# RWKV chunk matrices stored as 128 by 64 and multiplied on quarters of the array; three moves per head pair on ScalarE instead of VectorE

## The diff under test

Only the two diagonal 64x64 blocks of each matrix are kept, one above the other: a matrix of two chunks is 128x64, the four of a pair 128x256. A product of two such matrices is two matmuls of 64x64 by 64x64, one on the quarter of the array with rows and columns 0 to 63 and one on that with rows and columns 64 to 127 (HALVES). The cross products of `unit`, `keys` and `kr`, the matmuls of `values` and `ends` and one matmul of `outputs` are cut in the same way; the transpose of R becomes matmuls with a 64x64 unit matrix. Masks lose their block condition and are 128x64. The moves of M2, Td and W2 go from VectorE to ScalarE, where each joins or precedes a move that was there, so VectorE counts 13 steps per pair instead of 16 and ScalarE 9 instead of 8. `ends` writes two PSUM banks instead of one and waits for ScalarE's KV in addition.

```diff
@@ -80,7 +80,8 @@
 CONST = {}
 _at = 0
 for _name, _n in [("ident", 128), ("iota", 128),
-                  ("incl64", 128), ("strict64", 128), ("low16", 128), ("up16", 128), ("upoff", 128),
+                  ("incl64", 128), ("in_chunk", 64), ("strict_chunk", 64), ("low16", 64), ("up16", 64), ("upoff", 64),
+                  ("unit", 64),
                   ("ind2", 2), ("incl8", 128), ("off32", 128), ("spread", 136),
                   ("cosa", 128), ("sina", 128), ("cosi", 64), ("sini", 64),
                   ("causal", 512), ("ones", 128)]:
@@ -115,10 +116,13 @@
     put("ident", np.eye(P))
     put("iota", np.broadcast_to(t, (P, P)))
     put("incl64", (s <= t) & (s // C64 == t // C64))
-    put("strict64", (s < t) & (s // C64 == t // C64))
-    put("low16", (s > t) & (s // 16 == t // 16))
-    put("up16", (s < t) & (s // 16 == t // 16))
-    put("upoff", (s < t) & (s // C64 == t // C64) & (s // 16 != t // 16))
+    s_in, t_in = s % C64, np.arange(C64)[None, :]
+    put("in_chunk", s_in <= t_in)
+    put("strict_chunk", s_in < t_in)
+    put("low16", (s_in > t_in) & (s_in // 16 == t_in // 16))
+    put("up16", (s_in < t_in) & (s_in // 16 == t_in // 16))
+    put("upoff", (s_in < t_in) & (s_in // 16 != t_in // 16))
+    put("unit", s_in == t_in)
     put("ind2", (s // 64 == np.arange(2)[None, :]))
     put("incl8", (s <= t) & (s // C8 == t // C8))
     put("off32", (s // C8 < t // C8) & (s // C32 == t // C32))
@@ -480,7 +484,7 @@
             return at_[:, flat - n:flat]
 
         (v.Wd, v.Md, v.Wo, v.R, v.W2, v.M2, v.W4, v.M4, v.M8, v.Td, v.Nt, v.KR) = (
-            take(512).rearrange("p (a b t) -> p a b t", a=2, b=TT) for n in range(12))
+            take(256).rearrange("p (a b t) -> p a b t", a=2, b=TT) for n in range(12))
         v.atok, v.khtok = (take(256).rearrange("p (a t) -> p a t", a=TT) for n in range(2))
         v.Xnv = take(256).rearrange("p (a b e) -> p a b e", a=2, b=TT)
         v.b = 4 * u
@@ -491,10 +495,11 @@
     PAIR_PE = {step: n + 1 for n, step in enumerate(
         ["turned", "unit", "keys", "square", "fourth", "kr", "eighth", "kr2", "r8", "rt", "off", "off2", "off3", "values", "ends"])}
     PAIR_DVE = {step: n + 1 for n, step in enumerate(
-        ["diag", "R", "off", "keys", "M2", "R2", "R4", "KR", "R8", "Td", "W2", "R10", "R11", "Xnv", "Yv", "AhT"])}
-    PAIR_ACT = {step: n + 1 for n, step in enumerate(["turned", "W2", "M4", "M8", "W4", "M2", "KV", "TNV"])}
-
-    BR = A(0, 4, 2 * TT * P)
+        ["diag", "R", "off", "keys", "R2", "R4", "KR", "R8", "R10", "R11", "Xnv", "Yv", "AhT"])}
+    PAIR_ACT = {step: n + 1 for n, step in enumerate(["turned", "W2", "M4", "M8", "Td", "W4", "M2", "KV", "TNV"])}
+
+    BR = A(0, 4, 2 * TT * C64)
+    HALVES = [slice(C64 * c, C64 * c + C64) for c in range(2)]
     Yv, TNV, AhT, bhtok, KV = A(3072, TT, 512), A(4096, TT, 512), A(5120, 4, T), A(6144, TT, 512), A(7168, 4, 4 * 64)
     vtok = gv
     Uu, Yy = A(16144, TT, 512), A(17168, TT, 512)
@@ -731,14 +736,15 @@
         def products(b, left, right):
             for p in range(2):
                 for tt in range(TT):
-                    o = (2 * p + tt) * P
-                    last = pe.matmul(ps[:, b, o:o + P], left[:, p, tt, :], right[:, p, tt, :], start=True, stop=True)
+                    o = (2 * p + tt) * C64
+                    for q in HALVES:
+                        last = pe.matmul(ps[q, b, o:o + C64], left[q, p, tt, :], right[q, p, tt, :], start=True, stop=True)
             return last
 
         def turned(v, i):
             if i > 1:
-                pe.wait_ge(v.ev, 16)
-                pe.wait_ge(v.ea, 8)
+                pe.wait_ge(v.ev, 13)
+                pe.wait_ge(v.ea, 9)
             for n, src in enumerate((at, bh, kh, v_)):
                 for tt in range(TT):
                     o = (2 * (n % 2) + tt) * P
@@ -747,38 +753,41 @@
 
         def cross(v, i, first, pairs_):
             for n, (left, right) in enumerate(pairs_):
-                for p in range(2):
-                    q = slice(64 * p, 64 * p + 64)
-                    for tt in range(TT):
-                        last = pe.matmul(ps[:, v.b + first + p, (2 * n + tt) * P:(2 * n + tt + 1) * P],
-                                         left[q, i, tt * P:(tt + 1) * P], right[q, i, tt * P:(tt + 1) * P],
-                                         start=True, stop=True)
+                for tt in range(TT):
+                    o = (2 * n + tt) * C64
+                    for c, half in enumerate(HALVES):
+                        t = slice(tt * P + C64 * c, tt * P + C64 * c + C64)
+                        for p, q in enumerate(HALVES):
+                            last = pe.matmul(ps[half, v.b + first + p, o:o + C64], left[q, i, t], right[q, i, t],
+                                             start=True, stop=True)
             last.then_inc(v.mm, 1)
 
         def unit(v, i):
             cross(v, i, 2, ((bt, at), (at, bt)))
 
         def keys(v, i):
-            pe.wait_ge(v.ea, 8 * (i // 2) + PAIR_ACT["turned"])
+            pe.wait_ge(v.ea, 9 * (i // 2) + PAIR_ACT["turned"])
             cross(v, i, 0, ((kt, at), (bt, rt)))
 
         def square(v, i):
-            pe.wait_ge(v.ev, 16 * (i // 2) + PAIR_DVE["off"])
+            pe.wait_ge(v.ev, 13 * (i // 2) + PAIR_DVE["off"])
             products(v.b + 2, v.Md, v.Wd)
             products(v.b + 3, v.Wd, v.Md).then_inc(v.mm, 1)
 
         def fourth(v, i):
-            pe.wait_ge(v.ev, 16 * (i // 2) + PAIR_DVE["M2"])
-            pe.wait_ge(v.ea, 8 * (i // 2) + PAIR_ACT["W2"])
+            pe.wait_ge(v.ev, 13 * (i // 2) + PAIR_DVE["keys"])
+            pe.wait_ge(v.ea, 9 * (i // 2) + PAIR_ACT["W2"])
             products(v.b, v.M2, v.R)
             products(v.b + 1, v.M2, v.W2)
             products(v.b + 2, v.W2, v.M2).then_inc(v.mm, 1)
 
         def one_head_kr(v, i, p):
-            q = slice(64 * p, 64 * p + 64)
+            q = HALVES[p]
             for tt in range(TT):
-                last = pe.matmul(ps[:, v.b + 3, (2 * p + tt) * P:(2 * p + tt + 1) * P],
-                                 kt[q, i, tt * P:(tt + 1) * P], rt[q, i, tt * P:(tt + 1) * P], start=True, stop=True)
+                o = (2 * p + tt) * C64
+                for c, half in enumerate(HALVES):
+                    t = slice(tt * P + C64 * c, tt * P + C64 * c + C64)
+                    last = pe.matmul(ps[half, v.b + 3, o:o + C64], kt[q, i, t], rt[q, i, t], start=True, stop=True)
             last.then_inc(v.mm, 1)
 
         def kr(v, i):
@@ -789,47 +798,48 @@
             one_head_kr(v, i, 1)
 
         def eighth(v, i):
-            pe.wait_ge(v.ev, 16 * (i // 2) + PAIR_DVE["R2"])
-            pe.wait_ge(v.ea, 8 * (i // 2) + PAIR_ACT["M4"])
+            pe.wait_ge(v.ev, 13 * (i // 2) + PAIR_DVE["R2"])
+            pe.wait_ge(v.ea, 9 * (i // 2) + PAIR_ACT["M4"])
             products(v.b, v.M4, v.R)
             products(v.b + 1, v.W4, v.M4).then_inc(v.mm, 1)
 
         def r8(v, i):
-            pe.wait_ge(v.ev, 16 * (i // 2) + PAIR_DVE["R4"])
-            pe.wait_ge(v.ea, 8 * (i // 2) + PAIR_ACT["M8"])
+            pe.wait_ge(v.ev, 13 * (i // 2) + PAIR_DVE["R4"])
+            pe.wait_ge(v.ea, 9 * (i // 2) + PAIR_ACT["M8"])
             products(v.b + 2, v.M8, v.R).then_inc(v.mm, 1)
 
         def r_turned(v, i):
-            pe.wait_ge(v.ev, 16 * (i // 2) + PAIR_DVE["R8"])
+            pe.wait_ge(v.ev, 13 * (i // 2) + PAIR_DVE["R8"])
             for p in range(2):
                 for tt in range(TT):
-                    o = (2 * p + tt) * P
-                    last = pe.transpose(ps[:, v.b, o:o + P], v.R[:, p, tt, :], ident)
+                    o = (2 * p + tt) * C64
+                    for q in HALVES:
+                        last = pe.matmul(ps[q, v.b, o:o + C64], v.R[q, p, tt, :], K("unit")[q], start=True, stop=True)
             last.then_inc(v.mm, 1)
 
         def off(v, i):
-            pe.wait_ge(v.ev, 16 * (i // 2) + PAIR_DVE["Td"])
+            pe.wait_ge(v.ea, 9 * (i // 2) + PAIR_ACT["Td"])
             products(v.b + 1, v.Wo, v.Td)
             products(v.b + 2, v.Td, v.Wo).then_inc(v.mm, 1)
 
         def off2(v, i):
-            pe.wait_ge(v.ev, 16 * (i // 2) + PAIR_DVE["W2"])
-            pe.wait_ge(v.ea, 8 * (i // 2) + PAIR_ACT["W4"])
+            pe.wait_ge(v.ea, 9 * (i // 2) + PAIR_ACT["W4"])
             products(v.b, v.W2, v.R)
             products(v.b + 3, v.W4, v.W2).then_inc(v.mm, 1)
 
         def off3(v, i):
-            pe.wait_ge(v.ev, 16 * (i // 2) + PAIR_DVE["R10"])
-            pe.wait_ge(v.ea, 8 * (i // 2) + PAIR_ACT["M2"])
+            pe.wait_ge(v.ev, 13 * (i // 2) + PAIR_DVE["R10"])
+            pe.wait_ge(v.ea, 9 * (i // 2) + PAIR_ACT["M2"])
             products(v.b + 1, v.M2, v.R).then_inc(v.mm, 1)
 
         def values(v, i):
             for p in range(2):
                 for tt in range(TT):
                     o = (2 * p + tt) * 64
-                    vv = vtok[:, tt, i * P + 64 * p:i * P + 64 * p + 64]
```

(77 more changed lines are left out.)

## The computation

```python
def rwkv7_scan(r, w, k, v, a, b):
    def step(S, inp):
        r_t, w_t, k_t, v_t, a_t, b_t = inp
        sa = jnp.einsum('bhij,bhj->bhi', S, a_t)
        S = S * w_t[:, :, None, :] + sa[..., None] * b_t[:, :, None, :] + v_t[..., None] * k_t[:, :, None, :]
        return S, jnp.einsum('bhij,bhj->bhi', S, r_t)
...
def even_mixer(...):
...
    y = rwkv7_scan(r_h, heads(decay, RWKV_HEADS), k_h, v_h, -kk, kk * a_h)
...
    return jnp.concatenate([gla_out, rwkv_out], -1) @ w_out
```

## Where the time went without the edit

| | |
|---|---|
| time, median of 3 | 3045.22 us |
| profiled execution, its time | 3043.57 us |
| span of the profiled execution | 3041.8 us |
| PE (matmul) busy | 2969.1 us, 98% |
| PEld (weight load) busy | 2498.6 us, 82% |
| DVE busy | 2214.9 us, 73% |
| ACT busy | 1531.5 us, 50% |
| mean granted TensorE clock | 0.982 |
| DMA, mean | 245 GB/s |

### Its profile

How to read it: one execution, slowest core, us unless ns; L and a number is a source line. 1 busy time by engine, 2 the same in 40 slices (tenths; PEclk the granted TensorE clock), 3 DMA queues, 4 the chain that set the end, 5 groups by cost and what they waited for, 6 DMA issues and landing times.

```text
span 3041.8 us, 42804 instructions
## 1 busy us (share of the span) xinstructions
PE 2969.1 (98%) x17659; PEld 2498.6 (82%) x17659; DVE 2214.9 (73%) x3433; ACT 1531.5 (50%) x1777; POOL 59.5 (2%) x92
## 2 busy tenths in 40 slices
PE   9899999999999999999999999999999899999999
PEld 7786999999888877599999988888646688888886
DVE  3844698776676667479877666667743599999998
ACT  3320445665445431144566544444121388888886
POOL 0000000000000000000000000000000000000000
PEclk9797999999999999999999999999999999999999
DMA  6002466777987743346676797873233299999997
GB/s 263 28 1 90 164 238 215 265 251 277 392 297 284 284 172 129 138 167 231 217 266 250 292 369 280 301 266 139 104 145 139 93 401 391 397 396 398 395 398 281
DMA packets 113650, 745.56 MB, mean 245 GB/s; under 512 B 9216, under 2 KB 44336, under 8 KB 50736
## 3 DMA queue, kind: packets, MB, share of 16 engines
q1 hardware_dynamic: 98576, 641.79, 56.9%
q10 hardware_dynamic: 7840, 72.11, 5.7%
q0 software_dynamic: 7040, 28.92, 2.4%
HBM read 655.23 MB, written 87.56 MB: 244 GB/s over the span
## 4 chain that ended last, share of the span: by engine, by line
PE 90%; DVE 7%; DMA 2%; ACT 1%; issue 0%; SPq 0%; ACTq 0%; DVEq 0%
PE ps L1482 21%; PE ps L1484 21%; PE ps L1483 21%; PE ps L407 8%; PE ps L392 4%; PE ps L1563 3%; PE ps L400 2%; PE ps L735 1%; PE ps L2776 1%; DMA gate_table<-arena 1%; DVE rounded L1733 1%; DVE ring_rounded L1733 1%; PE ps L3032 1%; DMA ring<-in_peer_dram 0%; PE ps L1528 0%; PE ps L2319 0%
## 5 line engine op out<-in xcount | busy, mean ns | idle before, releaser
L1482 PE MATMUL ps<-rounded 128*128 128x256 f32 (+1 forms) x2224 | 753.8, 339 | 9.5 <-DVE rounded L1733 5.9
L1483 PE MATMUL ps<-rounded 128*128 128x256 f32 (+1 forms) x2160 | 724.6, 335 | 0.0
L1484 PE MATMUL ps<-rounded 128*128 128x512 f32 (+1 forms) x2128 | 722.8, 340 | 0.0
L2966 DVE TENSOR_TENSOR rounded<-ring,rounded 128x1024 fp32r<-128x1024 f32 x420 | 486.3, 1221 | 39.7 <-ACT rounded L2961 37.4
L1482 PEld LDWEIGHTS ps<-rounded 128*128 128x128 f32 x2224 | 424.1, 191 | 54.6 <-issue 10.6
L1483 PEld LDWEIGHTS ps<-rounded 128*128 128x128 f32 x2160 | 412.0, 191 | 40.6
L1484 PEld LDWEIGHTS ps<-rounded 128*128 128x128 f32 x2128 | 405.7, 191 | 43.5
L2961 ACT CAST rounded<-ring 128x1024 fp32r<-128x1024 f32 x420 | 408.9, 1048 | 33.0 <-DMA ring<-in_moe_dram 32.9
L1852 DVE TENSOR_TENSOR rounded<-ring,rounded 128x1024 fp32r<-128x1024 f32 x256 | 313.7, 1225 | 83.9 <-ACT rounded L1671 83.6
L1671 ACT CAST rounded<-ring 128x1024 fp32r<-128x1024 f32 x256 | 268.3, 1049 | 144.5 <-PE ps L1484 128.2
L1484 PE MATMUL ps<-rounded,ring_rounded 128*128 128x256 f32 x1120 | 315.4, 282 | 0.0
(11 more groups left out here) (634 smaller groups left out, 4479.6 us busy)
## 6 DMA issues: line engine op xcount, KB each, us to landing
ring<-in_peer_dram SPq DMA_DIRECT2D x256, 1024.0 KB, 5.5
ring<-in_moe_dram SPq DMA_DIRECT2D x105, 2048.0 KB, 12.5
ring<-in_wfix_dram SPq DMA_DIRECT2D x38, 2048.0 KB, 8.1
hidden_table<-ring ACTq DMA_DIRECT2D x32, 1024.0 KB, 4.2
gate_table<-arena ACTq DMA_DIRECT2D x16, 2048.0 KB, 11.5
arena<-gate_table SPq DMA_DIRECT2D x32, 1024.0 KB, 8.2
arena<-hidden_table SPq DMA_DIRECT2D x32, 1024.0 KB, 10.3
expert_rows<-lnrow POOLq DMA_DIRECT2D x33, 512.0 KB, 7.0
```

The costliest lines, as they stand in the source:

```text
L1482: pe.matmul(dst, lh, rh, start=start, stop=False, **kw)
L1483: pe.matmul(dst, lh, rl_, start=False, stop=False, **kw)
L1484: return pe.matmul(dst, ll, rh, start=False, stop=stop, **kw)
L2966: dve.tensor_tensor(w_lo[m % NUNIT], unit_raw(m), w_hi[m % NUNIT].bitcast(F32), ALU.subtract)\
```

## Timing with the edit

Change in run time: -1.5%.

The changed kernel takes 2999.39 us, the median of 4 runs (2997.62 to 3004.02), against 3045.81 us, the median of 4 runs of the kernel before: a ratio of 0.985, 95% interval 0.9833 to 0.9867, so 40 to 51 us less. The forecast was 3012 us, 2996 to 3031.

The account below looks back on a forecast made before the run. In the chunk stage VectorE, then TensorE sets the pace; about 4, 10 and 5 us off each round give about 39 us for two, weighed down to 33 for the clock: 3012 us, range 2996 to 3031.

Parts of the forecast that it names:

- TensorE and its products: RWKV chunk matrices, products of a round: 0.94 us per product becomes 0.45 to 0.55, 24 us become 13 to 15, minus 10.
- The masks: First part of a round, paced by VectorE: halved masks and R operations, both copies gone, about 4 us less.
- Values and ends: Last 10.5 us of a round: quarter-array work and no more alternating tile shapes, minus 5 us.
- The clock: Quarter matmuls could pull the fall to 0.50 into the chunk stage, leaving 15 to 20 us saved; weighed in: minus 33.
- The danger: Chunk stage: clock falls to 0.50; if quarters also do not overlap, 3075 us; slower by over 0.3%: chance 0.06.
- That the saving reached the end: Everything behind the chunk stage follows in order, so its saving should reach the end nearly whole.

## Looking back

### Why the prediction was right, and which step of it was not

**The main cause.** The kernel became 46 us faster. The largest part, 21.8 us, came in the stretch from the first product of a round to its last, which TensorE bounds, because work on one diagonal 64x64 quarter of the array now overlaps work on the other. The rest is the masks (8.2 us), `values` and `ends` (12.2), the transposes between the rounds (0.5) and the pass behind them (1.7), by the two traces.

A quarter matmul costs 0.117 us one after the other on the same quarter and 0.058 us when its neighbours in the order are on the other quarter. The first figure is fitted: with the quarter changing after every matmul, every four and every twelve, 24 matmuls took 1.40, 1.72 and 2.44 us. A product of four full matmuls took 0.94 us; eight quarter matmuls one after the other would take 8 x 0.117 = 0.94 us, so nothing would be won; alternating they take 0.47. With the matmuls of each step sorted by quarter, and everything else of the change kept, the stretch of the second round grew from 12.99 to 19.09 us, so 6.1 of its 11.0 us of gain were lost; the remainder of the overlap, where the sorted rows meet, rests on the fit. The kernel then took 3018.0 us instead of 2999.4, some 8 us of it through a lower clock in the first round. What is hidden, the load of the weights or the multiplication, these runs do not separate. The Trainium skill, TensorEngine Tiling (Array Packing), section Tiling Modes, says that different tiles can load weights and multiply in parallel; these runs agree, with 0.058 against 0.117 us.

**TensorE and its products (right).** The forecast took 0.45 to 0.55 us for a product, from one group of eight quarter matmuls in the trace before, which took 0.39 us on all four quarters, and expected 24 us to become 13 to 15. Measured: 0.47 to 0.50 us, and 13.3 and 13.0 us. That two quarters would overlap was assumed there and not shown: the group in the trace before ran on four.

**The masks (right).** VectorE sets the pace from `unit` to `fourth`, and the forecast expected about 4 us less a round. They went from 8.83 to 5.11 and 4.38 us, with operations at 280 and 420 ns where the estimate had 0.28 and 0.42. In the kernel before, moving only the plain copies to ScalarE took them from 8.83 to 7.47 us, so the two copies made there are 1.4 us of it.

**Values and ends (right, a little small).** Forecast minus 5 us a round, measured minus 6.1. In `ends` a large part was not size at all: in the kernel before, sorted so that matmuls with 128x128 weights come first and those with 128x64 weights behind them, `ends` took 3.2 us a round instead of 5.9. The Trainium skill, TensorEngine Tiling (Array Packing), section Tiling Modes, says that a change of the tiling mode drains TensorE; this run agrees, with 1.62 instead of 2.93 us for a pair of heads when there is one such change instead of seven. What the quarters did for `values` was not tested by itself.

**The clock (this step failed: its term was far too large).** The forecast counted 39 us at full clock and gave 6 of them back for the case that quarter matmuls pull the granted clock down to 0.50 inside the stage. The stretches of products ran at 0.98 and 1.00. The clock did fall in the stage, once: it had risen to 1.00 by 142 us, TensorE then stood idle for 1.99 us while VectorE masked, and soon after its first products had begun the clock was granted at 0.50, from 145.0 to 148.3 us. The first round's masks took 5.11 us for it where the second round needed 4.38, so the term was 0.7 us and not 6. Nor did such a fall need the quarters: the kernel before with only `ends` reordered issues the same full-size matmuls up to there as the kernel before, and it shows the same fall, from 146.0 to 149.3 us, behind 2.33 us of idle time, while the profiled run of the kernel before idled for 1.08 us and stayed at 1.00. The first squares of the changed kernel, of the one with `ends` reordered, and of the kernel before, and then the windows at 0.50 of the first two:

```profile
144.45 1.59 PE L741 MATMUL ps<-arena 64*64 64x64 f32 x32 [1.99 <-DVE arena L1232]
```

```profile
145.66 3.53 PE L735 MATMUL ps<-arena 128*128 128x128 f32 x16 [2.33 <-DVE arena L1216]
```

```profile
145.57 2.05 PE L735 MATMUL ps<-arena 128*128 128x128 f32 x16 [1.08 <-DVE arena L1214]
```

```profile
145.00:148.30 3.30, 3.24 (x64) 3.05 (x60) 2.59 (x12) 0.83 (x3) 0.00 (x0) 0.50 0.02 5
```

```profile
146.00:149.30 3.30, 3.30 (x18) 3.30 (x17) 3.27 (x10) 0.08 (x1) 0.00 (x0) 0.50 0.00 0
```

The danger was real all the same: with each step sorted by quarter the clock stayed at 0.50 for 24 us of the first round, and its stretch took 27.4 us instead of 19.1. Of the 13 us between the forecast saving of 33 and the measured 46, the term for the clock is 6, the stage beyond its 39 us is 3.6, and the pass behind it 1.7; the rest is within the spread of the runs (6.4 us after, 7.6 before).

**What the forecast left out (1.7 us).** The pass behind the stage takes 32.02 us instead of 33.76. Its first matmul per head is cut into quarters too and takes 0.41 instead of 0.62 us at a clock of 0.50. There are 16 of them, 3.3 us; the whole of it does not arrive, as the chain of waits before the output projection now ends on VectorE.

**The three moves and the narrower tiles (a small part).** In the kernel before, the three moves on ScalarE alone gave 3042.6 against 3043.9 us, no measurable difference, and in the changed kernel, back on VectorE, 3000.6 us. Full-width moves and sums beside quarter matmuls gave 3002.3 us, and a stretch of 14.6 instead of 13.0 us. They are affordable because TensorE bounds the stretch: it was busy for 12.70 of 12.99 us.

**That the saving reached the end (right).** The stage and the pass behind it gave 44.4 us by the two traces, and the spans differ by 43.5.

### What to carry to other kernels

Block-diagonal products with blocks of 64 belong on the two diagonal quarters of the array, with the quarters alternating from one matmul to the next; twelve in a row on one quarter and then twelve on the other took 2.44 us for 24 matmuls, alternating 1.40. Before cutting matmuls, look whether TensorE is busy throughout the stretch and whether the moves of the other engines fit in the halved time; here two copies of 128x512 on ScalarE (1.07 us) ran just over the other pair's matmuls and held TensorE up for 0.24 us, two of 128x256 (0.65 us) did not, and VectorE's sums of 128x512 held it up for 0.58 and 0.30 us. Matmuls with weights of one shape should stand together: that reordering alone took 2.6 us off a round of `ends`.

### What the hardware showed beyond that

- TensorE overlaps quarters only among near neighbours in its order: where a row of matmuls on one quarter meets a row on the other, 0.18 us is hidden, about one and a half matmuls of 0.117 us; rows of 4, 8 and 12 fit the same two numbers.
- The two diagonal quarters write to the same PSUM bank here, each to its own 64 partitions, and overlap all the same (0.058 us a matmul).
- A clock at 0.50 need not rise under quarter matmuls that leave no gap: with the products sorted by quarter it stayed at 0.50 for 23.9 us, from 143.55 to 167.45, with TensorE shown busy for all of them. In the changed kernel, where the quarters alternate, it rose 3.3 us after it had fallen, and with the three copies back on VectorE after some 7 us. In the sorted kernel the rise came 0.9 us after the transpose of R had begun, whose matmuls alternate between the two diagonal quarters, the first since the fall to do so; that this raised it is not shown.
